# Cross attention: value products of two heads at once, 512 moving columns, keys of two heads ahead of them

**Profiler page.** One profiled execution on the slowest core, in us unless ns is written; L12 is line 12 of the kernel. 1 busy time (PEld: TensorE's weight loads), 2 busy tenths in 40 slices (PEclk: granted clock), 3 DMA queues, 4 the chain that ended last, 5 costly groups with the idle time before them and its releaser, 6 DMA issues.

```text
span 3220.5 us, 36641 instructions
## 1 busy us (share of the span) xinstructions
PE 3212.8 (100%) x14930; PEld 2672.1 (83%) x14930; DVE 1568.5 (49%) x1859; ACT 1095.6 (34%) x1473; POOL 1330.0 (41%) x551
## 2 busy tenths in 40 slices
PE   9999999999999999999999999999999999999999
PEld 7888888888888888888888877888888888988888
DVE  6441276554234431576544268545544486454421
ACT  4222333322222223433222355543223475432222
POOL 4444433544454444434444433225444213154443
PEclk9999999999999999999999999999999999999999
DMA  4223322332232322322332322323223223232322
GB/s 153 98 99 103 118 79 73 111 98 98 94 110 98 99 98 98 115 79 87 104 99 95 111 90 75 120 97 103 98 94 101 99 96 134 92 105 98 98 92 85
DMA packets 93239, 321.58 MB, mean 100 GB/s; under 512 B 10512, under 2 KB 14992, under 8 KB 93072
## 3 DMA queue, kind: packets, MB, share of 16 engines
q1 hardware_dynamic: 87680, 312.07, 29.3%
q10 hardware_dynamic: 5392, 7.17, 0.7%
HBM read 316.05 MB, written 2.10 MB: 99 GB/s over the span
## 4 chain that ended last, share of the span: by engine, by line
PE 99%; ACT 0%; DVE 0%; issue 0%; ACTq 0%; DVEq 0%
PE bank L381 20%; PE bank L385 20%; PE bank L382 20%; PE bank L396 9%; PE bank L397 9%; PE bank L403 9%; PE bank L366 1%; PE bank L367 1%; PE bank L370 1%; PE bank L722 0%; PE bank L855 0%; PE bank L849 0%; PE bank L850 0%; PE bank L581 0%; PE bank L573 0%; PE bank L574 0%
## 5 line engine op out<-in xcount | busy, mean ns | idle before, releaser
L2625 POOL TENSOR_TENSOR wlo<-raw,whi 128x1024 fp32r<-128x1024 f32 x535 | 1326.5, 2489 | 1870.0 <-ACT whi L1037 1869.8
L1037 ACT ACTIVATE whi<-raw 128x1024 fp32r<-128x1024 f32 x588 | 612.3, 1052 | 597.5 <-PE bank L403 411.4
L381 PE MATMUL bank<-gxh,whi 128*128 128x512 f32 x1536 | 600.2, 391 | 0.0
L382 PE MATMUL bank<-gxl,whi 128*128 128x512 f32 x1536 | 597.7, 389 | 0.0
L396 PE MATMUL bank<-gxh,whi 128*128 128x512 f32 x1248 | 487.6, 391 | 0.9 <-ACT whi L1037 0.9
L397 PE MATMUL bank<-gxl,whi 128*128 128x512 f32 x1248 | 485.7, 389 | 0.0
L381 PE MATMUL bank<-f_hh,whi 128*128 128x512 f32 x1034 | 402.2, 389 | 0.0
L382 PE MATMUL bank<-f_hl,whi 128*128 128x512 f32 x1034 | 402.2, 389 | 0.0
L385 PE MATMUL bank<-gxh,wlo 128*128 128x512 f32 x1536 | 379.6, 389 | 0.0
L1864 DVE TENSOR_TENSOR f_u<-bank,R 128x512 f32<-128x512 f32 x132 | 91.2, 691 | 583.1 <-PE bank L403 583.1
L381 PEld LDWEIGHTS bank<-gxh,whi 128*128 128x128 f32 x1536 | 288.4, 188 | 61.0 <-issue 0.7
(11 more groups left out here) (431 smaller groups left out, 3675.9 us busy)
## 6 DMA issues: line engine op xcount, KB each, us to landing
raw<-stream SPq DMA_DIRECT2D x588, 512.0 KB, 3.3
xa_mem<-memT ACTq DMA_DIRECT2D x2, 1024.0 KB, 6.2
m_dk<-decay ACTq DMA_DIRECT2D x2, 514.0 KB, 4.7
x<-xT ACTq DMA_DIRECT2D x4, 256.0 KB, 5.2
x<-xT SPq DMA_DIRECT2D x4, 256.0 KB, 6.7
outT<-x SPq DMA_DIRECT2D x2, 512.0 KB, 3.0
m_ct<-cos ACTq DMA_DIRECT2D x2, 256.0 KB, 2.7
m_sn<-sin ACTq DMA_DIRECT2D x2, 256.0 KB, 3.0
```

The source lines that it names most:

```text
L381: pe.matmul(out, seq(hi, k, P), h, start=first and k == 0, stop=False)
L382: pe.matmul(out, seq(hi, k, P), l, start=False, stop=False)
L1037: act.activation(M.whi[r][:, :], M.raw[r][:, :], ACT.Copy).then_inc(*S.tick("hi", u))
L2625: pool.tensor_tensor(M.wlo[r][:, :], M.raw[r][:, :], M.whi[r][:, :].bitcast(F32), ALU.subtract).then_inc(*S.tick("lo", u))
```

**Timings so far.**

- time, median of 3: 3227.89 us (3225.61 to 3229.62)
- the profiled execution, its time: 3221.78 us
- its span: 3220.5 us
- TensorE matmuls busy: 3212.8 us, 100% of the span, 14930 matmuls
- TensorE idle, all waits listed: 1.1, 0.9 and 0.5 us, each once
- TensorE busy from 2000 to 2125 us (most of the first cross attention): 125.0 us of 125.0
- VectorE busy: 1568.5 us, 49%
- ScalarE busy: 1095.6 us, 34%
- GpSimd busy: 1330.0 us, 41%
- granted TensorE clock: 1.00 in every stretch asked for

**Task.**

```python
def mem_cross_attention(h, mem, norm_mem, w_q, w_kv, w_o):
    B, S, _ = h.shape
    m = rms_norm(mem, norm_mem)
    q = (h @ w_q).reshape(B, S, MEM_HEADS, MEM_HEAD_DIM)
    k, v = jnp.split(m @ w_kv, 2, axis=-1)
    k = k.reshape(B, -1, MEM_HEADS, MEM_HEAD_DIM)
    v = v.reshape(B, -1, MEM_HEADS, MEM_HEAD_DIM)
    s = jnp.einsum('bqhd,bkhd->bhqk', q, k).astype(jnp.float32) * (MEM_HEAD_DIM ** -0.5)
    p = jax.nn.softmax(s, axis=-1).astype(v.dtype)
    o = jnp.einsum('bhqk,bkhd->bqhd', p, v).reshape(B, S, D_MODEL)
    return o @ w_o
```

**Change tried.** A value unit now holds two 128 x 512 weight tiles, that is 512 columns of two heads, so that it is 12 matmuls of 512 columns; a pair of heads takes four units, and there are as many units as before. The values of a pair lie in two full PSUM banks, are copied out as 512 columns, and have one SBUF buffer for both pairs. In TensorE's order three key units stand ahead of the first scores of a pair and the fourth behind them; the value units follow, the first one ahead of the second scores. In the second pair `attend(2)` comes right behind the last value unit. ScalarE and VectorE have their orders changed to match.

```diff
@@ -37,8 +37,8 @@
 LRU_HEADS = 4
 LRU_C = 8.0
 
-X_UNITS = (("xq", 0), ("xq", 1), ("xk", 0), ("xv", 0), ("xk", 1), ("xv", 1), ("xq", 2), ("xq", 3), ("xk", 2), ("xv", 2),
-           ("xk", 3), ("xv", 3))
+X_UNITS = [(kind, n, j) for pair in range(2) for kind, per in (("xq", 2), ("xk", 2), ("xv", 4))
+           for n in (range(2 * pair, 2 * pair + 2) if per == 2 else (pair,)) for j in range(per)]
 X_EARLY = 3
 M3_UNITS = [("m3x", t) for t in range(5)] + [("m3w", 0), ("m3x", 5), ("m3x", 6), ("m3w", 1), ("m3x", 7), ("m3w", 2),
                                               ("m3g", 0), ("m3g", 1), ("m3w", 3)] + [("m3g", t) for t in range(2, 8)]
...
@@ -260,9 +259,9 @@
             out = self.group(f"xa{a}", [("yh", KD * SEQ, F32R), ("yl", KD * SEQ, F32R), ("mh", KD * MEM, F32R),
                                         ("ml", KD * MEM, F32R)])
             out |= self.scoped(f"xa{a}", [("msq", KD * MEM, F32)])
-            out |= self.group(f"xa{a}", [(name + str(n), cols, F32R) for name, cols in (("Q", 2 * SEQ), ("K", 2 * MEM),
-                                                                                        ("V", 2 * MEM))
+            out |= self.group(f"xa{a}", [(name + str(n), cols, F32R) for name, cols in (("Q", 2 * SEQ), ("K", 2 * MEM))
                                          for name in (name + "h", name + "l") for n in range(2)])
+            out |= self.group(f"xa{a}", [("Vh", 2 * SEQ, F32R), ("Vl", 2 * SEQ, F32R)])
             out |= self.scoped(f"xa{a}", [("mem", KD * MEM, F32)])
             out |= self.group(f"xa{a}", [
                 ("pr0", NB * MEM, F32), ("pr1", NB * MEM, F32), ("pth", 2 * SEQ, F32R), ("ptl", 2 * SEQ, F32R),
...
@@ -838,26 +837,25 @@
         def key(h, j):
             unit(("xk", a, h, j), next_bank("Kl", a, h, j)[:, 0:MEM], mp)
 
-        def value(h, j, banks):
-
-            u = U["xv", a, h, j]
+        def value(pair, j, banks):
+
+            u = U["xv", a, pair, j]
             hi, lo = M.whi[u % SLOTS], M.wlo[u % SLOTS]
             pe.wait_ge(*S.at("hi", u))
             for t in range(2):
-                for k in range(4):
-                    at = (4 * j + k) * MEM + t * P
-                    pe.matmul(banks[t][:, 0:MEM], T["mh"][:, at:at + P], seq(hi, k, MEM), start=j == 0 and k == 0, stop=False)
-                    pe.matmul(banks[t][:, 0:MEM], T["ml"][:, at:at + P], seq(hi, k, MEM), start=False, stop=False)
+                for k in range(2):
+                    at = (2 * j + k) * MEM + t * P
+                    pe.matmul(banks[t][:, :], T["mh"][:, at:at + P], seq(hi, k), start=j == 0 and k == 0, stop=False)
+                    pe.matmul(banks[t][:, :], T["ml"][:, at:at + P], seq(hi, k), start=False, stop=False)
             pe.wait_ge(*S.at(*low_part(u)))
             for t in range(2):
-                for k in range(4):
-                    at = (4 * j + k) * MEM + t * P
-                    mm = pe.matmul(banks[t][:, 0:MEM], T["mh"][:, at:at + P], seq(lo, k, MEM), start=False,
-                                   stop=j == 1 and k == 3)
+                for k in range(2):
+                    at = (2 * j + k) * MEM + t * P
+                    mm = pe.matmul(banks[t][:, :], T["mh"][:, at:at + P], seq(lo, k), start=False, stop=j == 3 and k == 1)
             mm.then_inc(*S.tick("used", u))
 
-        def value_banks(h):
-            return [next_bank("Vl", a, h, t) for t in range(2)]
+        def value_banks(pair):
+            return [next_bank("Vl", a, pair, t) for t in range(2)]
 
         def scores(h):
             x = h % 2
...
@@ -886,17 +884,17 @@
                 tr.then_inc(*S.tick("turn3", a, h, s))
 
         def attend(h):
-            x = h % 2
             for j in range(2):
                 b = claim(4 + j, "y3", a, 2 * h + j) if h == XH - 1 else next_bank("y3", a, 2 * h + j)
                 for s in range(2):
-                    pe.wait_ge(*S.at("Vl", a, h, s))
+                    pe.wait_ge(*S.at("Vl", a, h // 2, s))
                     pe.wait_ge(*S.at("pt3", a, h, s))
                 for s in range(2):
-                    cols = slice(s * MEM + j * P, s * MEM + (j + 1) * P)
-                    pe.matmul(b[:, :], T[f"Vh{x}"][:, cols], seq(T["pth"], s), start=s == 0, stop=False)
-                    pe.matmul(b[:, :], T[f"Vh{x}"][:, cols], seq(T["ptl"], s), start=False, stop=False)
-                    mm = pe.matmul(b[:, :], T[f"Vl{x}"][:, cols], seq(T["pth"], s), start=False, stop=s == 1)
+                    at = s * SEQ + h % 2 * MEM + j * P
+                    cols = slice(at, at + P)
+                    pe.matmul(b[:, :], T["Vh"][:, cols], seq(T["pth"], s), start=s == 0, stop=False)
+                    pe.matmul(b[:, :], T["Vh"][:, cols], seq(T["ptl"], s), start=False, stop=False)
+                    mm = pe.matmul(b[:, :], T["Vl"][:, cols], seq(T["pth"], s), start=False, stop=s == 1)
                 mm.then_inc(*S.tick("pv3", a, h, j))
 
         b = claim(6, "mroot", a)
...
@@ -909,13 +907,16 @@
         query(1, 1)
         pe.wait_ge(*S.at("ml", a, 0))
         pe.wait_ge(*S.at("ml", a, 1))
-        for h in range(2):
-            key(h, 0)
-            key(h, 1)
-            banks = value_banks(h)
-            value(h, 0, banks)
-            value(h, 1, banks)
-            scores(h)
+        key(0, 0)
+        key(0, 1)
+        key(1, 0)
+        scores(0)
+        key(1, 1)
+        banks = value_banks(0)
+        value(0, 0, banks)
+        scores(1)
+        for j in range(1, 4):
+            value(0, j, banks)
         query(2, 0)
         turn(0)
         query(2, 1)
...
@@ -926,17 +927,16 @@
         attend(1)
         key(2, 0)
         key(2, 1)
-        banks = value_banks(2)
-        value(2, 0, banks)
+        key(3, 0)
         scores(2)
-        value(2, 1, banks)
-        key(3, 0)
         key(3, 1)
-        banks = value_banks(3)
-        value(3, 0, banks)
+        banks = value_banks(1)
+        value(1, 0, banks)
         scores(3)
+        value(1, 1, banks)
         turn(2)
-        value(3, 1, banks)
+        value(1, 2, banks)
+        value(1, 3, banks)
         attend(2)
         pairs = [(seq(T["yh"], k), seq(T["yl"], k)) for k in ALL_Y]
         arrive = [("y3", a, k) for k in ALL_Y]
...
@@ -1328,13 +1328,13 @@
             act.activation(seq(T[f"Kh{h % 2}"], j, MEM), bank[BANK["k", a, h, j]][:, 0:MEM], ACT.Copy).then_inc(
                 *S.tick("Kh", a, h, j))
 
-        def values_hi(h):
-            act.wait_ge(*S.at("used", U["xv", a, h, 1]))
-            if h > 1:
-                act.wait_ge(*S.at("pv3", a, h - 2, 1))
+        def values_hi(pair):
+            act.wait_ge(*S.at("used", U["xv", a, pair, 3]))
+            if pair:
+                act.wait_ge(*S.at("pv3", a, 1, 1))
             for t in range(2):
-                act.activation(seq(T[f"Vh{h % 2}"], t, MEM), bank[BANK["v", a, h, t]][:, 0:MEM], ACT.Copy).then_inc(
-                    *S.tick("Vh", a, h, t))
+                act.activation(seq(T["Vh"], t), bank[BANK["v", a, pair, t]][:, :], ACT.Copy).then_inc(
+                    *S.tick("Vh", a, pair, t))
 
         def exponentials(h):
             x = h % 2
...
@@ -1387,24 +1387,23 @@
         ahead(("xk", a, 0, 0))
         query_hi(1, 1)
         ahead(("xk", a, 0, 1))
+        key_hi(0, 0)
+        ahead(("xk", a, 1, 0))
+        key_hi(0, 1)
+        ahead(("xk", a, 1, 1))
+        key_hi(1, 0)
+        exponentials(0)
         ahead(("xv", a, 0, 0))
-        key_hi(0, 0)
+        key_hi(1, 1)
         ahead(("xv", a, 0, 1))
-        key_hi(0, 1)
-        ahead(("xk", a, 1, 0))
-        ahead(("xk", a, 1, 1))
+        normalise(0)
+        exponentials(1)
+        ahead(("xv", a, 0, 2))
+        ahead(("xv", a, 0, 3))
+        normalise(1)
         values_hi(0)
-        exponentials(0)
-        ahead(("xv", a, 1, 0))
-        key_hi(1, 0)
-        ahead(("xv", a, 1, 1))
-        key_hi(1, 1)
-        normalise(0)
         ahead(("xq", a, 2, 0))
         ahead(("xq", a, 2, 1))
-        values_hi(1)
-        exponentials(1)
-        normalise(1)
         ahead(("xq", a, 3, 0))
         query_hi(2, 0)
         turned_hi(0)
...
@@ -1417,23 +1416,22 @@
         ahead(("xk", a, 2, 1))
         query_hi(3, 1)
         y_hi(1)
-        ahead(("xv", a, 2, 0))
         key_hi(2, 0)
-        ahead(("xv", a, 2, 1))
+        ahead(("xk", a, 3, 0))
         key_hi(2, 1)
-        ahead(("xk", a, 3, 0))
+        ahead(("xk", a, 3, 1))
+        key_hi(3, 0)
         exponentials(2)
-        ahead(("xk", a, 3, 1))
-        values_hi(2)
+        ahead(("xv", a, 1, 0))
+        key_hi(3, 1)
+        ahead(("xv", a, 1, 1))
         normalise(2)
-        ahead(("xv", a, 3, 0))
-        key_hi(3, 0)
-        ahead(("xv", a, 3, 1))
-        key_hi(3, 1)
+        exponentials(3)
+        ahead(("xv", a, 1, 2))
+        turned_hi(2)
+        ahead(("xv", a, 1, 3))
         ahead(("xo", a, 0))
-        turned_hi(2)
-        exponentials(3)
-        values_hi(3)
+        values_hi(1)
```

(62 more changed lines are left out.)

**After the run.** Change in run time: +0.28%.

The changed kernel took 3236.46 us (median of 8 runs, 3229.50 to 3238.82), the kernel before 3226.76 us beside it (8 runs, 3224.30 to 3229.98). The ratio is 1.0028, with a 95% interval of 1.0019 to 1.0038: slower by 0.3%, about 9 us. Ratios here are worked out from all runs of two kernels, so that they can differ a little from the ratio of the two medians. The profiled execution took 3235.83 us.

The account below looks back on a forecast made before the run. TensorE was taken to bound the kernel: 3227.9 us, less 2.7 for the wider value units, plus 4.2 for the waits ahead of `attend(2)`, gives 3229.4 us, no change that counts. Range 3225.5 to 3235 us.

Parts of the forecast that it names:

- That TensorE bounds the kernel and only its cycles and waits count: Whole kernel: TensorE's chain is 99% its own, waits 2.5 us together; wider copies on ScalarE and VectorE cost nothing by themselves.
- The saving, 16 value units at 0.17 us, 2.7 us in all: Value units of both stages: 2.72 us each in place of 2.89, so 2.7 us less.
- That `attend(2)` would now wait for the values' low parts: Second pair, behind the last value unit: TensorE idle about 2.1 us in each stage, 4.2 us in all.
- VectorE's queue: Low parts of the second pair's values: VectorE follows ScalarE's copies at once, 0.69 us for the last one.
- the hand-over from VectorE to TensorE: End of the chain ahead of `attend(2)`: the sum ends with VectorE's 0.69 us, no time added until TensorE's next product.
- That the clock would stay: TensorE's matmuls: 512 columns priced at 227 ns each throughout, with no term for a slower clock.
- That the second head's scores would just fit: Second head of a pair: one key and one value unit, 5.6 us, just cover softmax and copies ahead of the low part.
- The way to slower that the prediction named, about 3236 us: Four scores stages wait 1.5 us each behind a weight unit's conversion, and the hand-over takes longer; slower had chance 0.12.
- The hand-over takes longer: Second half of the way to slower: hand-over longer than the 2.1 us a stage; no size of its own given.

**Why the prediction was wrong.**

The main cause of the measured 9 us is TensorE's wait for the low parts of the second pair's values, ahead of `attend(2)` (the products with the values of head 2), and the halved clock behind it. In each of the two cross attention stages the wait is 3.4 us and the twelve products after it take 4.40 us in place of 2.75, together 5.05 us. With that wait alone put into the kernel before (2.4 us of it, and the same halved clock) the kernel took 3235.27 us for 3226.68. With the whole change kept but twelve other products put into the gap it took 3229.58 us, a ratio of 1.0004 (0.9995 to 1.0013).

- That TensorE bounds the kernel and only its cycles and waits count: right. With the gap filled, the stages' lengths come within 0.15 us of the old ones although the copies on ScalarE and VectorE are the new, wide ones.
- The saving, 16 value units at 0.17 us, 2.7 us in all: right. The changed kernel's value units run at 0.227 us for each matmul, 2.72 us a unit.
- That `attend(2)` would now wait for the values' low parts: the right place and the right wait. It was priced at 2.1 us a stage, 4.2 us in all, and this is the term that failed. It was made up of ScalarE's two copies and one subtraction of VectorE, with VectorE free at once. It measured 3.4 us, and the halved clock after it, 1.65 us a stage, was not in the sum at all: 5.05 us a stage and 10.1 us in all, where 4.2 stood.
- The part of this that is VectorE's queue: the values' low parts stood behind four normalisations, which took 5.48 us beside GpSimd's subtractions and 1.14 us before without them. With the two swapped in VectorE's order the wait was 1.0 us shorter in each stage and the kernel took 3231.85 us. The Trainium skill, "SBUF — State Buffer", section "SBUF: two separate sides", says that VectorE in some modes and GpSimd hold one pair of ports as an exclusive lock, and that the one that comes second stands still for the whole instruction. The trace agrees: two of the four took 2.49 and 2.45 us, about GpSimd's own 2.4 us, and the last took 0.34 us, when GpSimd was done.
- The part of it that is the hand-over from VectorE to TensorE: the sum went from the end of the last subtraction to TensorE's next product in no time. In every trace with this wait 0.26 us lay between them. With the 2.1 us of the sum and the 1.0 us of the queue it makes up the 3.4 us.
- That the clock would stay: the prediction took the full clock of the kernel before for granted, without naming it. Nowhere in its cross attention does TensorE pause, so its trace could not show what a pause costs. In the changed kernel, and in the kernel before with that wait alone put in, once at 2.4 us and once made 3.4 us long, all six waits came with a stretch at 1.2 GHz, and the 12 products of 512 columns behind them took 4.09 to 4.41 us, and 5.26 us behind one of the longest waits, in place of 2.75.
- That the second head's scores would just fit: missed by a little. TensorE waited 0.4 us (0.6 us by the starts) in the first pair of each stage, and ScalarE loads its table for the exponentials there, 1.28 us, which the estimate of "just fits" left out. In the second pair there is no table load, the order is the same, and nothing waits; that the load is the cause rests on this comparison, as no run left it out.
- The way to slower that the prediction named, about 3236 us, has the right time by luck and mostly the wrong reason. It put 1.5 us on each of four scores, behind a weight unit's conversion. The keys' low part does stand behind one (1.23 us on VectorE), but the scores cost 0.6 us twice. "The hand-over takes longer" is the half of it that came true, and the clock was not in it.

Summed anew for the two stages: -2.7 for the wide products, +1.2 for the scores, +6.8 for the waits, +3.3 for the clock, 8.6 us, where the stages measured 9.0.

**What to carry to other kernels.**

On an engine that never pauses, a change of shape is worth what its units' pace shows, here 2.7 us of 3227; what it does to the order is worth more. Ask of every consumer what its last producer is now, and how many engines the data passes in between: a PSUM result that two engines must split before TensorE reads it needs independent work on TensorE ahead of that read. Here 3.4 us of it was missing, and 2.7 us of it left a wait of about 0.6 us by the starts. Price such a hand-over by the place that the step has in its engine's queue, with what the neighbour engine does at that time, add the 0.26 us until TensorE goes on, and reckon that TensorE may come back at half its clock.

**What the runs showed of the hardware that was not expected.**

- The lower clock does not follow a wait by its length alone. In the changed kernel with the values' low parts put ahead of the normalisations, a wait of 2.2 us ahead of `attend(2)` was followed by it in the first stage (granted clock 0.57 over the next 4 us) and not in the second (1.00). In the mixers of the first stack, one in each layer, which the change does not touch, TensorE waits 2.2 us for VectorE in some executions. This mixer's wait was followed by 1.00 in both layers of the changed kernel's execution, and by 0.57 and 0.58 in both layers of the kernel before with the wait of `attend(2)` made 3.4 us long; over the five traces with such a mixer's wait, the lower clock followed 5 of 9. What decides it stays open; the waits of 0.5 us that twelve other products in the gap left ahead of `attend(2)` were not followed by it in either stage. These rows are windows of TensorE behind the mixer's waits, first of the changed kernel, then of the one with the wait of 3.4 us (the granted clock is the number after the five engines):

```profile
507.00:511.00 4.00, 4.00 (x29) 3.75 (x30) 3.04 (x8) 0.63 (x1) 0.00 (x0) 1.00 0.00 0
1437.80:1441.80 4.00, 4.00 (x29) 3.75 (x30) 3.04 (x8) 0.63 (x1) 0.00 (x0) 1.00 0.02 4
```

```profile
507.10:511.10 4.00, 3.98 (x17) 3.61 (x18) 2.63 (x6) 0.00 (x0) 0.00 (x0) 0.57 0.00 0
1439.60:1443.60 4.00, 4.00 (x17) 3.67 (x18) 2.25 (x6) 0.00 (x0) 0.00 (x0) 0.58 0.00 0
```

- The mixer's wait hangs on which of two instructions goes first, VectorE's second multiply-add (`m_cg`) or GpSimd's subtraction, and it moves TensorE by 2.2 us. By the records VectorE's starts first in all twelve places of the six traces. Where it leads by 0.050 or 0.051 us (3 places) it takes 0.75 us and GpSimd's takes 2.96 us; where it leads by 0.043 to 0.047 us (9 places) it takes 2.99 us and GpSimd's 2.39 us. So the start in the record does not tell who goes first, and a few thousandths of a us go with the outcome. In one execution of the changed kernel with the values' low parts put ahead of the normalisations VectorE lost it in the first layer (3.77 us for the two instructions) and not in the second (1.54 us). This race fits the scatter of the unchanged kernel, 3221.99 to 3229.98 us over 34 timed runs, but only one execution of it has a trace, so that this is argued and not shown. All five other traces show the wait in at least one layer; whether any of the changes alters how often it comes is left open.
